# Rate's token-shift mix divided between ScalarE and VectorE, and one weight split moved ahead of the value's mix

### What is the reference?

```python
x_prev = jnp.pad(h[:, :-1], ((0, 0), (1, 0), (0, 0)))
xx = x_prev - h
xs = h[None] + xx[None] * mu[:, None, None, :]
x_r, x_w, x_k, x_v, x_a, x_g = xs[0], xs[1], xs[2], xs[3], xs[4], xs[5]
rkv = jnp.einsum('pbtd,pde->pbte', jnp.stack([x_r, x_k, x_v]), w_rkv)
w = -jax.nn.softplus(-(w0 + jnp.tanh(x_w @ w1) @ w2)) - 0.5
a = jax.nn.sigmoid(a0 + (x_a @ a1) @ a2)
g = jax.nn.sigmoid(x_g @ g1) @ g2
```

### Which lines change?

ScalarE multiplies the differences by the rate's gains, eight tiles into XA, after the high half of unit 2 and before it reads the first key chunk. VectorE then adds hT over all eight tiles in one operation, instead of eight multiply-adds. The semaphore `differences` counts the four blocks of differences and also takes the place of the wait after each. VectorE's low half of unit 3 (`lo_upto(4)`) moves ahead of the value's mix (`mix(2, 3)`), and the rate's mix ahead of the value's own low half (`mix_to_lo(1, 2, 1)`).

```diff
+        differences, rate_weighted = sem("differences"), sem("rate_weighted")
...
             hi_upto(3)
+            act.wait_ge(differences, 4)
+            for k in range(KT):
+                ins = act.activation(XA[:, k], xxT[:, k], ACT.Copy, scale=gain("mu4", k))
+            ins.then_inc(rate_weighted, 1)
             read_chunk("k", 0, by_feature(kT))
             hi_upto(4)
             mix_to_hi(2, 1)
...
             def mix_tiles(order, mu, ks):
 
-                dst = XA if order == 3 else XM[order % 2]
                 for k in ks:
-                    ins = dve.scalar_tensor_tensor(dst[:, k], xxT[:, k], gain(f"mu{mu}", k), hT[:, k],
+                    ins = dve.scalar_tensor_tensor(XM[order % 2][:, k], xxT[:, k], gain(f"mu{mu}", k), hT[:, k],
                                                    ALU.mult, ALU.add)
...
-                step(dve.tensor_scalar(xxT[:, s, 0:1], hT[:, s, 0:1], -1.0, None, ALU.mult))
+                dve.tensor_scalar(xxT[:, s, 0:1], hT[:, s, 0:1], -1.0, None, ALU.mult).then_inc(differences, 1)
+                dve.wait_ge(differences, b + 1)
...
             dve.wait_ge(first_lo, 4)
+            lo_upto(4)
             mix(2, 3)
-            lo_upto(4)
+            dve.wait_ge(rate_weighted, 1)
+            dve.tensor_tensor(XA, XA, hT, ALU.add).then_inc(mixed, 1)
             mix_to_lo(1, 2, 1)
-            mix(3, 4)
             lo_upto(5)
```

### What does the profiler show before the change?

One profiled execution on the slowest core, in us unless ns is written; L12 is line 12 of the kernel. 1 busy time (PEld: TensorE's weight loads), 2 busy tenths in 40 slices (PEclk: granted clock), 3 DMA queues, 4 the chain that ended last, 5 costly groups with the idle time before them and its releaser, 6 DMA issues.

```text
span 1431.8 us, 22758 instructions
## 1 busy us (share of the span) xinstructions
PE 1396.6 (98%) x9470; PEld 1203.4 (84%) x9470; DVE 956.6 (67%) x1476; ACT 745.1 (52%) x1234; POOL 66.3 (5%) x62
## 2 busy tenths in 40 slices
PE   6999999999999999999999999999999999999998
PEld 5789898888889888888889877878888897788887
DVE  7796676756666686666667544576666667666565
ACT  5773323545547575555453456555545535555453
POOL 0014260000010000000000000000000000000000
PEclk9999999999999999999999999999999999999999
DMA  9420004455565424555565544545555543355551
GB/s 325 138 84 14 20 3 177 177 194 189 185 219 177 140 68 147 181 202 177 206 228 177 198 158 144 176 157 196 179 203 194 194 137 130 132 180 189 191 191 59
DMA packets 35287, 230.44 MB, mean 161 GB/s; under 512 B 4192, under 2 KB 5536, under 8 KB 8560
## 3 DMA queue, kind: packets, MB, share of 16 engines
q1 hardware_dynamic: 33376, 223.43, 45.1%
q0 software_dynamic: 1808, 5.56, 1.2%
HBM read 227.90 MB, written 1.05 MB: 160 GB/s over the span
## 4 chain that ended last, share of the span: by engine, by line
PE 89%; DVE 8%; ACT 1%; issue 1%; DMA 0%; SPq 0%; DVEq 0%; ACTq 0%
PE bank L1780 17%; PE bank L1781 16%; PE bank L1782 16%; PE bank L1905 16%; PE bank L1908 8%; PE bank L2161 2%; DVE wlo L956 2%; PE bank L1737 1%; DVE arena L1190 1%; PE bank L1978 1%; DVE arena L1313 1%; PE bank L1997 1%; PE bank L2291 1%; PE bank L2295 0%; PE bank L2178 0%
## 5 line engine op out<-in xcount | busy, mean ns | idle before, releaser
L956 DVE TENSOR_TENSOR wlo<-raw,whi 128x1024 fp32r<-128x1024 f32 x416 | 507.1, 1239 | 258.4 <-ACT whi L438 254.0
L438 ACT ACTIVATE whi<-raw 128x1024 fp32r<-128x1024 f32 x416 | 432.7, 1058 | 363.9 <-PE bank L1782 259.0
L1780 PE MATMUL bank<-whi,XHL 128*128 128x512 f32 x872 | 342.4, 393 | 0.0
L1781 PE MATMUL bank<-wlo,XHL 128*128 128x512 f32 x872 | 339.6, 389 | 0.0
L1782 PE MATMUL bank<-whi,XHL 128*128 128x512 f32 x872 | 339.5, 389 | 0.0
L1905 PE MATMUL bank<-XHL,whi 128*128 128x512 f32 x1008 | 316.6, 395 | 0.2
L1908 PEld LDWEIGHTS bank<-XHL,wlo 128*128 128x128 f32 x1008 | 189.4, 188 | 44.5
L1908 PE MATMUL bank<-XHL,wlo 128*128 128x256 f32 x1008 | 198.0, 278 | 0.0
L1780 PEld LDWEIGHTS bank<-whi,XHL 128*128 128x128 f32 x872 | 163.7, 188 | 34.6 <-issue 2.1
L1782 PEld LDWEIGHTS bank<-whi,XHL 128*128 128x128 f32 x872 | 163.7, 188 | 34.4
L1781 PEld LDWEIGHTS bank<-wlo,XHL 128*128 128x128 f32 x872 | 163.8, 188 | 32.6 <-issue 0.5
(11 more groups left out here) (308 smaller groups left out, 1326.8 us busy)
## 6 DMA issues: line engine op xcount, KB each, us to landing
raw<-in_w_mlp SPq DMA_DIRECT2D x128, 1024.0 KB, 4.9
raw<-in_w_rv SPq DMA_DIRECT2D x8, 1024.0 KB, 4.9
raw<-in_w_rg SPq DMA_DIRECT2D x8, 1024.0 KB, 4.9
raw<-in_w_reo SPq DMA_DIRECT2D x8, 1024.0 KB, 4.9
raw<-in_w_k SPq DMA_DIRECT2D x4, 1024.0 KB, 10.8
raw<-in_w_v SPq DMA_DIRECT2D x4, 1024.0 KB, 10.1
raw<-in_w_r SPq DMA_DIRECT2D x4, 1024.0 KB, 4.8
raw<-in_w_rwo SPq DMA_DIRECT2D x4, 1024.0 KB, 5.1
```

What stands on the lines that cost most here:

```text
L438: act.activation(whi[:, u % SPLIT_RING, ks], raw[:, u % RAW_RING, ks], ACT.Copy).then_inc(hi_done, 1)
L956: dve.tensor_tensor(wlo[:, u % SPLIT_RING, ks], raw[:, u % RAW_RING, ks], whi[:, u % SPLIT_RING, ks].bitcast(F32), ALU.subtract).then_inc( ...
L1780: pe.matmul(out_, xh[xs], wh[ws], start=start, stop=False)
L1781: pe.matmul(out_, xh[xs], wl[ws], start=False, stop=False)
```

### How fast was the old version?

| | |
|---|---|
| median of 3 runs | 1431.16 us (1430.78 to 1431.48) |
| the profiled execution's own time | 1433.61 us |
| its span | 1431.8 us |
| PE busy | 1396.6 us (98%) |
| DVE busy | 956.6 us (67%) |
| ACT busy | 745.1 us (52%) |
| chain that ended last | PE 89%, DVE 8%, ACT 1%, issue 1% |
| 28 to 34 us: PE, DVE, ACT busy | 5.89, 6.00, 2.91 of 6.00 |
| 34 to 40 us: PE, DVE, ACT busy | 4.83, 6.00, 3.81 of 6.00 |
| 40 to 46 us: PE, DVE, ACT busy | 5.51, 6.00, 4.73 of 6.00 |
| granted TensorE clock, 10 to 110 us | 1.00 of full speed in each stretch |

### Did it help?

New time over old: 0.9982, so close to no change.

The changed kernel takes 1428.40 us, the kernel before 1430.85 us beside it (median of 11 runs each). The ratio is 0.9982, 95% interval 0.9974 to 0.9990: faster by 2.45 us, with 1.4 to 3.7 us in the interval. In a later series of runs it was 1429.12 against 1431.47 us, ratio 0.9983 (0.9973 to 0.9993).

The account below looks back on a forecast made before the run. The prediction took VectorE to set the pace between 28 and 42 us, with TensorE standing twice; saving 1.3 + 0.5 = 1.8 us, up to 1.9 with issue, against 1431.16 gave 1429.3 us, range 1428.3 to 1431.2.

Parts of the forecast that it names:

- both stands: TensorE's two waits for VectorE between 28 and 42 us, 1.3 and 0.5 us, both claimed to be saved.
- the split: VectorE's low half of the key's last weight unit, put ahead of the value's mix, forecast from 31.7 to 34.1 us.
- the multiplies: ScalarE's eight multiplies before the next high half, forecast at about 3.0 us, from 26.5 to 29.6.
- the wide addition: VectorE's one operation adding the rate after the value's mix, forecast at about 2.3 us, ending at 39.6.
- the second stand: TensorE's wait for the rate's mix, forecast to go: 0.5 us saved.
- VectorE's idling: VectorE's wait for the later high half before the moved split, forecast at some 0.9 us.
- the next split: VectorE's split after the value's late high half, first part forecast near 43.0 us, needed at 43.4.
- the term for the two stands: The saving from TensorE's two waits between 28 and 42 us, forecast as 1.3 + 0.5 = 1.8 us.
- the first term: TensorE's wait for the low half of the second key chunk's second unit, forecast as 1.3 us saved.
- TensorE end the key near 39.8 us: End of TensorE's key work, forecast near 39.8 us, where the rate's mix would already be ready.

### Why was the prediction wrong?

The prediction said: VectorE's queue makes TensorE stand twice between 28 and 42 us, 1.3 us for the low half of the key's last weight unit and 0.5 us for the rate's mix; the change removes both stands; 1.8 us come out, 1429.3 us, 0.13%, with 0.93 on a change within 0.2%. The kernel became 2.45 us faster (1428.40 against 1430.85 us, ratio 0.9982, interval 0.9974 to 0.9990). That is 0.18%, still inside the band of 0.2%, but clear of zero.

**The main cause.** VectorE's order makes the gain, by two moves together: it splits the key's last weight unit ahead of the value's mix, and it makes the rate's mix ahead of the value's own low half. With these two moves alone, and the rate's mix back on VectorE as eight multiply-adds, the kernel took 1428.94 us against 1431.47 before, as the whole change did (1429.12), and among runs at full granted clock 1427.61 against 1427.56 and 1429.81. By the first move TensorE gets the low half of the key's last unit before it asks for it. By the second the rate's mix is ready 2.15 to 2.2 us earlier, counted from VectorE's first sum of squares, since the value's low half, 2.28 us, no longer stands ahead of it. TensorE started the decay and rate products some 0.05 us behind that mix before, and does so now wherever its own loads are in time. Everything after keeps that distance: in the first two traces it was 1.65 us at these products and 1.72 us at 1244 us. The two moves were not run apart. That neither would do alone is an estimate from rows: with the split moved alone the rate's mix would end near 43.6 us and not at 41.6, as it is; with the rate's mix moved alone the wait of 1.5 us for the key's low half would stay.

**What removes the stands: the order, and the second one only in part.** The prediction had both stands going, the first by the order and the second by ScalarE's multiplies and the one wide addition. The first goes by the order, as predicted. For the second the multiplies aren't needed: with them and the wide addition in the old order only 0.6 us was gained in the stage, and 1430.72 against 1431.45 us in time. In the new order the rate's mix is ready 32.08 us after the first sum of squares with eight multiply-adds and 32.16 us after it with the multiplies and the addition. The multiplies cost 3.29 us of ScalarE ahead of the next high half, and so 0.94 us of idling on VectorE, and the addition saves VectorE 3.25 - 2.29 = 0.96 us. And the second stand isn't gone: the weight loads still wait 0.3 us for the mix, of 0.7 before.

**The prices of the steps: right.** The multiplies were put at 3.0 us and took 3.29; VectorE's idling at 0.9 and was 0.94; the split at 31.7 and came at 31.75; the wide addition at 2.3 and took 2.29, ending at 39.49 where 39.6 was forecast; the next split was to have its first part at 43.0, and as a whole ran from 41.60 to 43.96. The Trainium skill, "ScalarE: Activation LUTs", section "What ACT_TABLE_LOAD costs", gives an operation with a pointer as scale 186 + 93 ns and 0.833 ns per element, less 93 ns of overlap when they follow each other, which is an estimate of 0.40 us for 256 elements. The trace agrees: 3.29 / 8 = 0.41 us.

**The step that failed: the term for the two stands.** The sum took it from PE's matmul rows, 1.3 + 0.5 = 1.8 us, and the decay and rate products came 2.15 to 2.2 us earlier. The waits of the weight loads add up better: before, 1.5 us for the low half, 0.7 for the rate's mix and 0.2 for a load of low-rank weights; after, 0.3 for the rate's mix; 2.1 us less. So the first term was 1.5 and not 1.3, the second 0.7 - 0.3 = 0.4 and not 0.5, and 0.2 us of a load wasn't in the sum. The prediction also had TensorE end the key near 39.8 us, behind the rate's mix at 39.6. In the execution of the changed kernel where no load was late the key's last matmul started at 39.21 us and the mix was ready at 39.57, so that VectorE's queue still sets the start of the rate's products. A 256-column matmul is shown as busy for 0.28 us here while the next starts 0.12 us behind it, so the last one before a stand covers some 0.16 us of it. The Trainium skill says the like of the whole engine: for how close a kernel is to its limit, matmul busy time is a bad measure, because matmuls are pipelined, and the busy share of the weight loads a good one ("Trainium Kernel Development and Optimization", section "Performance Expectations"). These stands point the same way: 1.8 us by the matmul rows, 2.1 by the weight loads, 2.15 to 2.2 measured.

**What was left out: a load that takes part of it back, in some executions.** The key's second chunk waits for the last low-rank weights. In the changed kernel's first profiled execution its weight loads waited 0.6 us for them, against 0.2 in the kernel before, and the stage gained 1.65 us instead of 2.15. In the four other profiled executions with the new order TensorE didn't wait for them.

**What became of the time.** Of the 0.9 us between the forecast 1429.3 and 1428.40, some 0.35 us is what the stands were worth beyond 1.8, and 0.3 us is the kernel before itself, which was 1430.85 us beside the changed one and not 1431.16. The rest, under 0.3 us, is within the scatter of the runs. The forecast also took a gain short of 0.2% as hardly to be told from none. Eleven runs of each kernel told it here, but not always: with the two moves alone eleven runs gave an interval of 0.9980 to 1.0003.

**TensorE's clock isn't the cause.** Between the first two traces 2.7 us more opened behind 1244 us (the spans differ by 4.4 us, the two traces by 1.7 us until there), where the granted clock was at its lower level (1.2 GHz) for most of 8 us in the kernel before and at the upper (2.4 GHz) in the changed one, with the same instructions and the same stands about it. It would have been easy to take this for a part of the result. But runs of equal clock differ by 2.25 us (at 1.000) and 2.36 us (at 0.998), as the medians of all runs do (2.35). And the place of the fall goes with neither order: in five other profiled executions, two in the old order and three in the new one, the clock fell between 942 and 945 us and stayed up at 1245. The Trainium skill, "TensorE: Matmul & The Clock Gate", section "What's actually happening", says that the monitor behind the gate runs freely and isn't reset by a kernel's start, so that one kernel differs from run to run. Our runs agree: 23 runs of the kernel before had mean granted clocks from 0.995 to 1.000 and took 1429.09 to 1435.65 us. Whether the change shifts the odds of such a fall a little can't be told from 12 runs.

### What carries over to other kernels?

When one engine's queue makes another wait, follow that queue to each operation that is awaited, and to the last of them above all: here the gain was what left the queue ahead of the last one, a low half of 2.28 us that was moved behind it, and the split moved forward kept the earlier wait from standing in the way. Sharing the mix with another engine gave nothing more, since the idling that it brought took as long as it saved. Price a stand of TensorE by the idle time of its weight loads, not by that of its matmuls. Where the clock scatters the runs by more than the effect, compare runs of equal granted clock, and traces from an early event that both share.

### What did the runs show of the hardware that was not expected?

In the kernel before the granted clock fell to half at 1126 us and again at 1245 us. None of TensorE's stands there was longer than 1.1 us (0.4, 1.1 and 0.9 us, with short transposes between them). At 1126 us all three had passed; at 1245 us the third had just begun. In the changed kernel's first profiled execution the clock fell at the first place and not at the second, with the same three stands at both. PE's timeline of the kernel before shows the price in the operations themselves; the eight transposes ahead of the last MLP, first before, then in the changed kernel:

```profile
1246.30 1.97 PE L1737 MATMUL bank<-c_ident,X 128*128 128x128 f32 x8 [0.95 <-DVE X L1110]
```

```profile
1244.58 1.09 PE L1743 MATMUL bank<-c_ident,X 128*128 128x128 f32 x8 [0.95 <-DVE X L1115]
```

They took 1.97 us against 1.09. On one chip a mean granted clock of 0.998 instead of 1.000 went with 1.7 us more in the kernel before (1431.48 against 1429.81) and 1.6 us more in the changed one (1429.12 against 1427.56), which is nearly the predicted gain of 1.8 us. The start scatters as well: the first sum of squares came between 7.30 and 8.85 us, as ScalarE's last square came later or earlier.

A granted clock of 1.00 in a window isn't always TensorE's pace there. From 14 to 16 us the kernel before started 16 matmuls and the changed one, in its first profiled execution, 9, the ones 0.12 us apart and the others 0.21, at 1.00 in both rows:

```profile
14.00:16.00 2.00, 1.96 (x16) 1.96 (x17) 2.00 (x3) 2.00 (x7) 0.00 (x0) 1.00 1.01 424
```

```profile
14.00:16.00 2.00, 1.96 (x9) 1.96 (x10) 2.00 (x3) 2.00 (x7) 0.00 (x0) 1.00 1.04 434
```

Why the same matmuls ran at two paces there stays open; at 24.8 us the two executions were level again.
